# Eighteen instead of sixteen expert weight slots, and GpSimd's transfers on SyncE's and ScalarE's queues

## The chip, the core and the metric

The kernel runs on one core of a Trainium2 chip. The metric is the device time of one execution in microseconds; a run gives one such time, and the median of several runs is compared. A profiled execution of the same program gives the rows that are read below. In those rows PE is TensorE, PEld its weight loads, ACT is ScalarE, DVE is VectorE, POOL is GpSimd and SP is SyncE, which only issues transfers. A name with a q behind it (SPq, ACTq) is an engine's instruction queue, where transfers are issued.

## What is computed

A sequence of 256 tokens of width 1024 goes through one block (attention over a pooled and a rotary branch, a gated feed-forward with a short convolution) and then through a second block of two layers. Each of these layers has a mixer (latent attention beside sparse attention), a layer norm, and a mixture of 16 experts, of which each token takes two in one group:

```python
for l in range(DEPTH_2):                       # 2 layers
    mix = hybrid_mixer(x, w_in[l], ..., w_o[l], pos, slopes, n_keep)
    x = layer_norm(ALPHA * x + mix, ln1_g[l], ln1_b[l])
    ffn = grouped_moe(x, router_w, router_bias, w_gate[l], w_up[l], w_down[l])
    x = layer_norm(ALPHA * x + ffn, ln2_g[l], ln2_b[l])
...
hg = jnp.einsum('nd,edf->nef', xt, w_gate)     # 16 experts, 1024 x 512 each
hu = jnp.einsum('nd,edf->nef', xt, w_up)
act = jax.nn.silu(hg) * hu * gates[:, :, None]
out = jnp.einsum('nef,efd->nd', act, w_down)   # 512 x 1024 each
```

All weights are float32. Those of one layer's experts are 16 times three matrices of 2 MB, about 100 MB in a layer, and each is read once.

## The kernel before

**The expert stage.** Each expert's three matrices are cut into six slabs of 1 MB (128 partitions x 2048 floats): two halves of the gate matrix, two of the up matrix, two of the down matrix. A layer has 96 slabs, numbered m = 0 to 95 in the order in which TensorE uses them. Slab m goes to slot m modulo 16, and the 16 slots (`moe_slots`, L386 to L390) are memory that other stages use too: slot 0 is `wide_b`, slots 1 to 3 the three buffers of the raw weight ring (`raw`), slot 4 `attention_slot`, slot 5 a part of `proj`, slots 6, 7 and 9 to 12 the six buffers of the split-weight rings (`moe_w`), slot 8 `xn`, slots 13 and 14 `q_t` and `k_t`, slot 15 `wide_a`. The trace names slabs by these memories.

SyncE issues the slabs in the order of m (`moe_load`, L550). A slab below 16 waits until its memory is free of the mixer's data: slot 0 for the semaphore `turned_a`, `raw` for the splits of the output weights, and so on. Slot 15 is filled by ScalarE (L1136), since the first layer norm's gain and shift lie in `wide_a` until they are used. A slab from 16 on waits for `moe_used`, which counts the slabs that TensorE is done with: slab m waits until slab m - 16 has been used.

TensorE's order in an expert step e is: raise (gate and up of expert e, two halves of four chunks, L2492 and L2493), turn the activations of expert e - 1, a gather for a later group while e is below 12, scatter expert e - 2 (L2524), lower expert e - 1 (L2501). `moe_used` rises by two after each half of a raise and by one after each half of a lowering.

**Between the layers.** When a layer's slabs are issued, SyncE issues the first three slabs of the next layer's input projection into `raw` (L590 to L592), each as soon as the last expert slab in its buffer has been used: `last_in_slot(RAW_SLOT + i) + 1`. ScalarE splits the first of them into its high part (L726) *before* it copies out the last expert's result (L1147 to L1149), and VectorE takes the low part (L1183). After the copy come ScalarE's second split and the squares of the layer norm (L785); the third split comes behind the turned rows of x (L797).

**GpSimd's transfers.** GpSimd issues eleven transfers of its own: router weights and biases at the start (L639, L640), a table of gains by columns once the first block is done (L647), and in each layer gain and shift of the first norm (L634, L635, into `wide_a`, after `turned_a`) and of the second (L712, 4 KB each, into `value`).

Of the kernel before, what the change touches and what calls it, by code (L numbers as in the profile page):

```python
# [33 lines left out]
P = 128  # L34
# [35 lines left out]
SLOTS = 64  # L70
# [36 lines left out]
MOE_SLOTS = 16  # L107
# [7 lines left out]
def first_down(e):  # L115
# [53 lines left out]
SEMAPHORES += """late_own late_in late_hot late_gathered late_xg late_raised late_silu late_gated  # L169
 late_turned late_act late_map late_lowered late_high late_out""".split()  # L170
# [61 lines left out]
def build(nc, A, out):  # L232

    ctx = ExitStack()
    with ctx:
# [64 lines left out]
        hot_gate = sb("hot_gate", [P, 2, HALVES, P])  # L300

# [85 lines left out]
        moe_slots = [wide_b[:]] + [raw[:, i, :] for i in range(RING)]  # L387
# [3 lines left out]
        RAW_SLOT, ATTENTION_SLOT, FIRST_RING, XN_SLOT, RING_SLOT, QK_SLOT, GAIN_SLOT = 1, 1 + RING, 6, 8, 9, 13, 15  # L391
        LATE_SLOTS = (0, FIRST_RING, FIRST_RING + 1, QK_SLOT, QK_SLOT + 1, XN_SLOT)
# [97 lines left out]
        def _(sp):  # L490
# [41 lines left out]
            for layer in range(LAYERS):  # L532
# [6 lines left out]
                load(b + L_IN_C, rows_of(w, 0, DC, D + 512, IN2 - D - 512))  # L539
                for i in range(2):  # L540
                    load(b + L_QUP + i, rows_of(A["w_q_up_2"][layer], 0, QC, 4 * MLA_D * i, 4 * MLA_D))
# [8 lines left out]
                def moe_load(m, src):  # L550
                    dst = moe_slots[m % MOE_SLOTS].rearrange("p (k n) -> p k n", k=src.shape[1])
                    if m == 0:
                        sp.wait_ge(S["turned_a"], 8 * (layer + 1))
                    elif m < ATTENTION_SLOT:
                        sp.wait_ge(S["lo_done"], b + L_O + 1 + m)
                    elif m < FIRST_RING:
                        sp.wait_ge(S["weighted"], 2 * HEADS * (2 * layer + 3))
                    elif m < XN_SLOT:
                        sp.wait_ge(S["slab_used"], b + L_O + 1)
                    elif m == XN_SLOT:  # L560
                        sp.wait_ge(S["heads_turned"], 4 * (layer + 1))
                    elif m < QK_SLOT:
                        sp.wait_ge(S["slab_used"], b + L_O + 2 + (m - RING_SLOT) // 2)
                    elif m < GAIN_SLOT:
                        sp.wait_ge(S["slab_used"], b + L_O + 4)
                    elif m == GAIN_SLOT:
                        return
                    elif m >= MOE_SLOTS:
                        moe_wait(sp, layer, "moe_used", m - MOE_SLOTS + 1)
                    sp.dma_start(dst, src).then_inc(S[f"moe_in{m % MOE_SLOTS}"], 16)  # L570

                for e in range(EXPERTS + 1):
                    if e < EXPERTS:
                        for h in range(2):
                            moe_load(first_pair(e) + 2 * h, gate_w[e, h])
                            if e == 0 and h == 0:
                                load(b + L_O + 3, rows_of(A["w_o_2"][layer], 6, 2, 0, D))
# [26 lines left out]
        def _(pool):  # L604
# [27 lines left out]
            def load_ln(gain, shift):  # L632

                pool.dma_start(ln_gb[:, 0, :], gain.partition_broadcast(P)).then_inc(S["ln_in"], 16)  # L634
                pool.dma_start(ln_gb[:, 1, :], shift.partition_broadcast(P)).then_inc(S["ln_in"], 16)  # L635

            for i in range(HALVES):
                root(1, i)
            pool.dma_start(router_w[:], A["router_w_2"].rearrange("(k p) e -> p k e", p=P)).then_inc(S["router_in"], 16)  # L639
            pool.dma_start(router_b[:], A["router_bias_2"].partition_broadcast(P)).then_inc(S["router_in"], 16)  # L640
# [3 lines left out]
            for layer in range(LAYERS):  # L644
                if layer == 0:
                    pool.wait_ge(S["x_updated"], 8)
                    pool.dma_start(conv[:].rearrange("p t c -> p (t c)")[:, 0:GAIN_COLUMNS], A["gain_columns"]).then_inc(S["columns_in"], 16)  # L647
# [42 lines left out]
                w.next("turned_a", 8)  # L690
                load_ln(A["ln1_g_2"][layer], A["ln1_b_2"][layer])
# [18 lines left out]
                moe_wait(pool, layer, "moe_hot_ready", 1)  # L710
                for row, src in zip(gain_rows, (A["ln2_g_2"][layer], A["ln2_b_2"][layer])):
                    pool.dma_start(row, src.unsqueeze(0)).then_inc(S["ln_in"], 16)  # L712
# [5 lines left out]
        def _(act):  # L718
# [49 lines left out]
            def table_params():  # L768
# [3 lines left out]
                act.dma_start(w_pool, A["w_pool"][0].rearrange("g c d -> c g d")).then_inc(S["tables_in"], 16)  # L772

# [192 lines left out]
            for layer in range(LAYERS):  # L966
# [165 lines left out]
                for e in range(EXPERTS):  # L1132
                    silu(e)
                    if e == 0:
                        act.wait_ge(S["ln_scaled"], 2 * HALVES * layer + HALVES)
                        act.dma_start(wide_a[:].rearrange("p (k n) -> p k n", k=2),  # L1136
                                      A["w_down_2"][layer].rearrange("e (p h k) n -> e h p k n", p=P, h=2)[1, 1])\
                            .then_inc(S[f"moe_in{GAIN_SLOT}"], 16)
                    if e:
                        turned_copied(e - 1)  # L1140
# [10 lines left out]
                def late_expert(e, t):  # L1151
                    act.wait_ge(S["late_gathered"], t + 1)
                    for c in range(DC):
                        ins = with_gains(xg[:, 0, 0, c, :], bank[0][:, SLOTS * c:SLOTS * (c + 1)], c)
                    ins.then_inc(S["late_xg"], 1)
                    act.wait_ge(S["late_raised"], t + 1)
                    nc.scalar.activation(silu_e, bank[1][0:SLOTS, :], ACT.Silu).then_inc(S["late_silu"], 1)
                    act.wait_ge(S["late_turned"], t + 1)
                    nc.scalar.copy(act_t[:, 0], bank[3][:, 0:SEQ].rearrange("p (c s) -> p c s", s=SLOTS))\
                        .then_inc(S["late_act"], 1)  # L1160
# [3 lines left out]
                        .then_inc(S["late_high"], 1)  # L1164
# [10 lines left out]
        def _(dve):  # L1175
# [221 lines left out]
            def experts(layer, earlier):  # L1397
# [87 lines left out]
                def late_expert(e, t):  # L1485
# [14 lines left out]
                    dve.wait_ge(S["late_silu"], t + 1)  # L1500
                    tt(act_out(act_e), by_slab(bank[1][SLOTS:P, :]), by_slab(silu_e), ALU.mult).then_inc(S["late_gated"], 1)
                    dve.wait_ge(S["late_act"], t + 1)
                    map_of(0).then_inc(S["late_map"], 1)
                    dve.wait_ge(S["late_map"], t + 1)
                    dve.wait_ge(S["late_high"], t + 1)
# [435 lines left out]
        def _(pe):  # L1941
# [326 lines left out]
            for layer in range(LAYERS):  # L2268
# [333 lines left out]
                def late_expert(e, t):  # L2602
# [10 lines left out]
                    pe.wait_ge(S["late_xg"], t + 1)  # L2613
# [10 lines left out]
                    pe.wait_ge(S["late_act"], t + 1)  # L2624
# [34 lines left out]
```

## Time and profile before

| | before |
|---|---|
| median of 3 runs | 1139.15 us (1138.63 to 1141.77) |
| span of the profiled execution | 1140.9 us |
| TensorE busy / VectorE / ScalarE / GpSimd | 95% / 50% / 38% / 8% |
| mean granted clock of TensorE | 0.974 of full |
| moved | 294.60 MB, 258 GB/s over the span |

The busy shares are means over stages with different limits, so the rows are read by stage. In the page's strip of 40 slices the transfer rate is 420 to 423 GB/s in slices 20 to 26 and 33 to 39, the two expert stages, and between 53 and 284 GB/s in most of the others. The chain of waits follows the work that ended last back through time; a piece of it that is a DMA is time in which TensorE's next instruction waited for a transfer.

### The profile page before, as it was taken

Reading aid. Unit: us, or ns where it says so; the run is one execution under the profiler, and the core shown is the slowest. Engines: PE = TensorE matmul, PEld = TensorE weight load, DVE = VectorE, ACT = ScalarE, POOL = GpSimd, SP = SyncE. Lnnn points to the kernel's source line nnn. Section 1 sums busy time; section 2 is a strip of 40 time slices with the busy share of each in tenths; the row PEclk is TensorE's granted clock in tenths of the full one; section 3 lists DMA queues with packets and bytes.
Section 4 is the critical chain, followed back from the end, with each engine's and each line's share of the span. In section 5 each row is a group of like instructions: output and inputs, shape, how many; then the busy total and the mean of one; then the engine's idle time right before and its main releaser. Section 6 shows DMA issues by size and latency. Waiting matters only on the chain.

```text
span 1140.9 us, 16233 instructions
## 1 busy us (share of the span) xinstructions
PE 1086.8 (95%) x6227; PEld 747.9 (66%) x6232; DVE 566.0 (50%) x1082; ACT 438.5 (38%) x797; POOL 92.1 (8%) x120
## 2 busy tenths in 40 slices
PE   7999998999999999899999999889989999999985
PEld 5898988999998788785344443358868744444332
DVE  4764376767667557748222222274685742222224
ACT  5345454555455345643112221143574521121111
POOL 2200000000000112520000000010252000000000
PEclk9999999999999998899999999999989999999998
DMA  8843255565564433357999999943242999999993
GB/s 284 272 147 117 75 169 173 176 197 171 186 205 163 140 125 118 112 193 322 423 420 420 421 421 420 419 164 119 108 151 89 389 371 420 420 421 421 420 420 128
DMA packets 81717, 294.60 MB, mean 258 GB/s; under 512 B 7268, under 2 KB 40402, under 8 KB 56946
## 3 DMA queue, kind: packets, MB, share of 16 engines
q1 hardware_dynamic: 79168, 287.20, 65.9%
q10 hardware_dynamic: 1682, 4.27, 1.0%
q0 software_dynamic: 800, 2.22, 0.5%
q8 instruction: 44, 0.72, 0.3%
q14 instruction: 23, 0.19, 0.0%
HBM read 292.62 MB, written 1.05 MB: 257 GB/s over the span
## 4 chain that ended last, share of the span: by engine, by line
PE 83%; DVE 6%; DMA 5%; ACT 3%; issue 2%; SPq 0%; ACTq 0%; DVEq 0%; POOL 0%
PE bank L2492 17%; PE bank L2501 9%; PE bank L2021 8%; PE bank L2023 7%; PE bank L2022 7%; DMA moe_w<-in_w_up 5%; PE bank L2082 4%; PE bank L2084 4%; PE bank L2083 4%; PE bank L1946 4%; PE bank L2524 3%; PE bank L2116 3%; PE bank L2479 2%; PE bank L2100 2%; PE bank L2137 1%
## 5 line engine op out<-in xcount | busy, mean ns | idle before, releaser
L1183 DVE TENSOR_TENSOR lo<-raw,hi 128x2048 fp32r<-128x2048 f32 (+3 forms) x78 | 167.0, 2147 | 62.6 <-ACT hi L726 62.3
L726 ACT CAST hi<-raw 128x2048 fp32r<-128x2048 f32 (+3 forms) x78 | 139.5, 1795 | 59.7 <-PE bank L2023 57.3
L1424 DVE TENSOR_TENSOR proj<-bank,proj 64x512 f32<-64x512 f32 x32 | 34.7, 1085 | 197.8 <-PE bank L2514 195.4
L2082 PE MATMUL bank<-xs,hi 128*128 128x256 f32 x448 | 128.5, 287 | 3.6 <-DVE xs L1213 1.5
L2021 PE MATMUL bank<-hi,xs 128*128 128x512 f32 (+2 forms) x312 | 125.0, 401 | 6.9 <-DVE xs L1217 3.7
L2083 PE MATMUL bank<-xs,hi 128*128 128x256 f32 x448 | 127.4, 284 | 0.0
L2084 PE MATMUL bank<-xs,lo 128*128 128x256 f32 x448 | 127.4, 284 | 0.0
L2023 PE MATMUL bank<-lo,xs 128*128 128x512 f32 (+2 forms) x312 | 118.4, 380 | 0.0
L2022 PE MATMUL bank<-hi,xs 128*128 128x512 f32 (+2 forms) x312 | 118.3, 379 | 0.0
L1114 ACT ACTIVATE proj<-bank 64x512 f32<-64x512 f32 x32 | 18.9, 590 | 204.7 <-PE bank L2493 204.7
L2082 PEld LDWEIGHTS bank<-xs,hi 128*128 128x128 f32 x448 | 86.6, 193 | 5.0 <-issue 3.5
L2492 PE MATMUL bank<-moe_w,xg 128*64 128x512 f32 x192 | 85.7, 592 | 2.6 <-DMA moe_w<-in_w_up 2.6
L2083 PEld LDWEIGHTS bank<-xs,hi 128*128 128x128 f32 x448 | 86.7, 194 | 0.4
L2084 PEld LDWEIGHTS bank<-xs,lo 128*128 128x128 f32 x448 | 86.6, 193 | 0.0
L2493 PE MATMUL bank<-moe_w,xg 128*64 128x512 f32 x192 | 85.5, 593 | 0.0
L1442 DVE SCALAR_TENSOR_TENSOR expert_out<-bank,slot_gate,expert_out 128x512 fp32r<-128x512 f32 x32 | 24.0, 751 | 116.2 <-ACT expert_out L1126 116.2
L615 POOL TENSOR_TENSOR stat<-stat,power 128x1 f32<-128x1 f32 (+2 forms) x15 | 16.6, 1106 | 709.6 <-DVE stat L1905 440.8
L2021 PEld LDWEIGHTS bank<-hi,xs 128*128 128x128 f32 x312 | 59.9, 192 | 16.8 <-DVE lo L1522 3.9
L1126 ACT ACTIVATE expert_out<-bank,slot_gate 128x512 fp32r<-128x512 f32 x32 | 22.0, 687 | 119.2 <-PE bank L2501 119.2
L2023 PEld LDWEIGHTS bank<-lo,xs 128*128 128x128 f32 x312 | 59.8, 192 | 10.7
L2022 PEld LDWEIGHTS bank<-hi,xs 128*128 128x128 f32 x312 | 60.1, 193 | 8.8
L2492 PEld LDWEIGHTS bank<-moe_w,xg 128*64 128x64 f32 x192 | 26.1, 137 | 57.7 <-issue 57.7
(303 smaller groups left out, 2180.0 us busy)
## 6 DMA issues: line engine op xcount, KB each, us to landing
raw<-in_w_up SPq DMA_DIRECT2D x40, 1024.0 KB, 5.2
raw<-in_w_in SPq DMA_DIRECT2D x28, 1024.0 KB, 5.3
moe_w<-in_w_gate SPq DMA_DIRECT2D x24, 1024.0 KB, 19.2
moe_w<-in_w_up SPq DMA_DIRECT2D x24, 1024.0 KB, 20.6
moe_w<-in_w_down SPq DMA_DIRECT2D x24, 1024.0 KB, 20.5
raw<-in_w_down SPq DMA_DIRECT2D x19, 1024.0 KB, 5.1
raw<-in_w_gate SPq DMA_DIRECT2D x10, 1024.0 KB, 16.2
raw<-in_w_o SPq DMA_DIRECT2D x8, 1024.0 KB, 5.0
```

The source lines that it names most:

```text
L726: nc.scalar.copy(high(n)[:, 0:size], raw[:, n % RING, 0:size]).then_inc(S["hi_done"], 1)
L1183: tt(low(n)[:, 0:size], raw[:, n % RING, 0:size], high(n)[:, 0:size].bitcast(F32), ALU.subtract).then_inc(S["lo_done"], 1)
L1946: return nc.tensor.transpose(dst, src, ident[0:src.shape[0], 0:src.shape[0]])
L2021: mm(out_, lhs_hi, rhs_hi, start=first, stop=False)
L2022: mm(out_, lhs_lo, rhs_hi, start=False, stop=False)
L2023: return mm(out_, lhs_hi, rhs_lo, start=False, stop=last)
L2082: mm(dst, wh[:, k, col], x_hi, start=k == 0, stop=False)
L2083: mm(dst, wh[:, k, col], x_lo, start=False, stop=False)
L2084: ins = mm(dst, wl[:, k, col], x_hi, start=False, stop=k == k_chunks - 1)
L2492: mm(to[0:SLOTS, :], rows_[:, kk, :], gate[:, k, :], start=kk == 0, stop=kk == DC - 1)
L2493: ins = mm(to[SLOTS:P, :], rows_[:, kk, :], up[:, k, :], start=kk == 0, stop=kk == DC - 1)
L2501: ins = mm(bank[2][SLOTS * c:SLOTS * (c + 1), :], act[:, kk, :], down[:, k, 512 * c:512 * (c + 1)], start=kk == 0, stop=kk == 3)
```

## The change

Two slots are added in front of the others, `early_w`, 16 KB in each partition. This memory is free because the scratch space for GpSimd's transfers shrinks to 1 KB (`dynamic_dma_scratch_size=1024`) and GpSimd issues no transfer any more. All other slots move up by two: slot 2 is `wide_b`, 3 to 5 are `raw`, 6 is `attention_slot`, 7 a part of `proj`, 8, 9 and 11 to 14 are `moe_w`, 10 is `xn`, 15 and 16 are `q_t` and `k_t`, 17 is `wide_a`. The slab that ScalarE loads into `wide_a` is now the up matrix's first half of expert 3, no longer a slab of expert 1's down matrix. The two new slots are filled as soon as SyncE comes to them; in the second layer they wait until the first layer's last slab in them has been used.

GpSimd's transfers go elsewhere: the router's to ScalarE behind its tables, the table of gains to SyncE behind the last slab of the first layer's input projection, the first norm's gain and shift to SyncE behind `turned_a`, the second norm's to ScalarE behind the load of `wide_a`. The semaphores for a second pass over full experts are merged to make room for two new ones; with these inputs that pass doesn't run.

```diff
-MOE_SLOTS = 16
+MOE_SLOTS = 18
...
+        early_w = sb("early_w", [P, 2, SLAB])
...
-        moe_slots = [wide_b[:]] + [raw[:, i, :] for i in range(RING)]
+        moe_slots = [early_w[:, i, :] for i in range(2)] + [wide_b[:]] + [raw[:, i, :] for i in range(RING)]
...
-        RAW_SLOT, ATTENTION_SLOT, FIRST_RING, XN_SLOT, RING_SLOT, QK_SLOT, GAIN_SLOT = 1, 1 + RING, 6, 8, 9, 13, 15
+        KEYS_SLOT, RAW_SLOT, ATTENTION_SLOT, FIRST_RING, XN_SLOT, RING_SLOT, QK_SLOT, GAIN_SLOT = 2, 3, 3 + RING, 8, 10, 11, 15, 17
...
                 load(b + L_IN_C, rows_of(w, 0, DC, D + 512, IN2 - D - 512))
+                if layer == 0:
+                    sp.wait_ge(S["x_updated"], 8)
+                    sp.dma_start(conv[:]...[:, 0:GAIN_COLUMNS], A["gain_columns"]).then_inc(S["columns_in"], 16)
...
-                    if m == 0:
+                    if m < KEYS_SLOT:
+                        if layer:
+                            moe_wait(sp, layer - 1, "moe_used", last_in_slot(m) + 1)
+                    elif m == KEYS_SLOT:
                         sp.wait_ge(S["turned_a"], 8 * (layer + 1))
+                        for row, param in enumerate((A["ln1_g_2"][layer], A["ln1_b_2"][layer])):
+                            sp.dma_start(ln_gb[:, row, :], param.partition_broadcast(P)).then_inc(S["ln_in"], 16)
...
+                act.dma_start(router_w[:], A["router_w_2"].rearrange("(k p) e -> p k e", p=P)).then_inc(S["router_in"], 16)
+                act.dma_start(router_b[:], A["router_bias_2"].partition_broadcast(P)).then_inc(S["router_in"], 16)
...
+                        for row, src in zip(gain_rows, (A["ln2_g_2"][layer], A["ln2_b_2"][layer])):
+                            act.dma_start(row, src.unsqueeze(0)).then_inc(S["ln_in"], 16)
...
-    nc = _bacc.Bacc("TRN2", target_bir_lowering=False, num_devices=1)
+    nc = _bacc.Bacc("TRN2", target_bir_lowering=False, num_devices=1, dynamic_dma_scratch_size=1024)
```

Two places show how the order of SyncE's transfers moves. The first is where a layer turns from the mixer's weights to the experts'. `in_w_o` are the output weights of the mixer, `in_w_gate` and `in_w_up` slabs of experts; in brackets is what the transfer waits for. Before:

```order
L496 DMA raw<-in_w_o 128x2x1024 [waits lo_done] x3
L570 DMA wide_b<-in_w_gate 128x2048 [waits turned_a]
L496 DMA raw<-in_w_o 128x2x1024 [waits lo_done]
L570 DMA raw<-in_w_up 128x2048 [waits lo_done]
L570 DMA raw<-in_w_gate 128x2048 [waits lo_done]
```

And with the change:

```order
L498 DMA raw<-in_w_o 128x2x1024 [waits lo_done] x3
L580 DMA early_w<-in_w_gate 128x2048
L580 DMA early_w<-in_w_up 128x2048
L563 DMA wide_a<-in_ln_g 128x1024 [waits turned_a]
L563 DMA wide_a<-in_ln_b 128x1024
L580 DMA wide_b<-in_w_gate 128x2048
L498 DMA raw<-in_w_o 128x2x1024 [waits lo_done]
L580 DMA raw<-in_w_up 128x2048 [waits lo_done]
```

Two expert slabs now stand in front of the wait for `turned_a`, and the norm's two transfers between that wait and `wide_b`.

The second place is the end of the first layer's slabs, where SyncE turns to the next layer's input projection (`raw<-in_w_in`). Before:

```order
L570 DMA moe_w<-in_w_up 128x2048 [waits moe_used]
L570 DMA moe_w<-in_w_down 128x2048 [waits moe_used]
L570 DMA q_t<-in_w_down 128x2048 [waits moe_used]
L570 DMA k_t<-in_w_down 128x2048 [waits moe_used]
L570 DMA wide_a<-in_w_down 128x2048 [waits moe_used]
L496 DMA raw<-in_w_in 128x2x1024 [waits lo_done,moe_used] x3
```

And with the change:

```order
L580 DMA wide_a<-in_w_up 128x2048 [waits moe_used]
L580 DMA early_w<-in_w_gate 128x2048 [waits moe_used]
L580 DMA early_w<-in_w_up 128x2048 [waits moe_used]
L580 DMA wide_b<-in_w_down 128x2048 [waits moe_used]
L580 DMA raw<-in_w_down 128x2048 [waits moe_used] x3
L498 DMA raw<-in_w_in 128x2x1024 [waits lo_done,moe_used] x3
```

The layer's last three slabs (93 to 95) now lie in the `raw` buffers themselves, into which the next layer's first three weights go; before they lay in `q_t`, `k_t` and `wide_a`.

## Rows read from the trace of the kernel before

**Rows 1.** The page, part 4: shares of the chain by engine.

```profile
PE 83%; DVE 6%; DMA 5%; ACT 3%; issue 2%; SPq 0%; ACTq 0%; DVEq 0%; POOL 0%
```

**Rows 2.** Windows of 20 us: busy time per engine, granted clock, DMA share, GB/s.

```profile
540.00:560.00 20.00, 20.00 (x101) 7.56 (x100) 4.42 (x9) 4.25 (x8) 0.00 (x0) 1.00 1.01 424
...
720.00:740.00 20.00, 17.72 (x92) 6.75 (x92) 5.04 (x9) 2.59 (x5) 0.00 (x0) 1.00 1.01 419
```

**Rows 3.** The chain in order of time: start us, length us, what.

```profile
695.85 3.58 PE bank L2501 x16
...
704.09 26.96 DMA moe_w<-in_w_up
...
736.58 3.61 PE bank L2501 x16
...
1075.01 3.58 PE bank L2501 x16
...
1083.71 26.33 DMA moe_w<-in_w_up
...
1115.56 3.61 PE bank L2501 x16
```

**Rows 4.** Lowering L2501 and raising L2492, 683 to 735 us: ns, starts, idle before.

```profile
L2501 PE MATMUL bank<-raw,act_t x8: 592/592/592, 709.7 to 711.0; 128*64 128x512 f32 x8
...
  DMA moe_w<-in_w_up: 2.3, 2
  DMA proj<-in_w_up: 1.2, 1
```

**Rows 5.** Timeline of SP, first layer: start us, length us, queue, line, transfer.

```profile
414.54 13.96 SPq L496 DMA_DIRECT2D raw<-in_w_o  x3
444.38 0.34 SPq L570 DMA_DIRECT2D wide_b<-in_w_gate  x1
...
515.72 0.43 SPq L570 DMA_DIRECT2D k_t<-in_w_down  x1
535.48 0.33 SPq L570 DMA_DIRECT2D wide_b<-in_w_gate  x1
...
704.09 2.13 SPq L570 DMA_DIRECT2D moe_w<-in_w_up  x1
```

**Rows 6.** Timeline of ACT around the first layer's end; in brackets idle before, releaser.

```profile
743.65 1.90 ACT L726 CAST hi<-raw 128x2048 fp32r<-128x2048 f32 x1 [2.32 <-DMA raw<-in_w_in]
...
746.67 0.69 ACT L1126 ACTIVATE expert_out<-bank,slot_gate 128x512 fp32r<-128x512 f32 x1 [1.12 <-PE bank L2501]
...
751.97 1.15 ACT L785 ACTIVATE proj<-x,stat 128x1024 f32<-128x1024 f32 x1 [2.82 <-DVE stat L1898]
...
761.51 1.95 ACT L726 CAST hi<-raw 128x2048 fp32r<-128x2048 f32 x1
```

**Rows 7.** Transfer issues at 385 to 400 and 455 to 465 us: median to landing.

```profile
raw<-in_w_in SPq DMA_DIRECT2D x1, 1024.0 KB, 5.2
...
raw<-in_w_o SPq DMA_DIRECT2D x1, 1024.0 KB, 4.9
```

**Rows 8.** ACT's timeline at 38 to 44 and at 539 us; GpSimd's router transfer to landing.

```profile
38.57 0.47 ACTq L772 DMA_DIRECT2D bias_h<-in_w_pool  x1
...
43.12 1.92 ACT L726 CAST hi<-raw 128x2048 fp32r<-128x2048 f32 x1 [2.61 <-PE bank L2023]
...
538.93 0.36 ACTq L1136 DMA_DIRECT2D wide_a<-in_w_down  x1
...
router_w<-in_router_w POOLq DMA_DIRECT2D x1, 64.0 KB, 6.5
```

**Rows 9.** Windows of 2 us: busy time per engine, granted clock, DMA share, GB/s.

```profile
448.00:450.00 2.00, 1.72 (x7) 1.32 (x8) 1.76 (x11) 1.70 (x9) 0.00 (x0) 0.50 0.98 403
...
746.00:748.00 2.00, 0.62 (x4) 0.00 (x0) 0.60 (x1) 1.33 (x2) 0.00 (x0) 1.00 0.53 213
...
756.00:758.00 2.00, 2.00 (x6) 0.73 (x5) 2.00 (x4) 0.00 (x0) 0.00 (x0) 0.50 0.04 8
```

More of the change, by code:

```diff
@@ L168 @@
 SEMAPHORES += list(MOE_COUNTS)
-SEMAPHORES += """late_own late_in late_hot late_gathered late_xg late_raised late_silu late_gated
- late_turned late_act late_map late_lowered late_high late_out""".split()
+SEMAPHORES += """late_own late_in late_hot late_gathered late_scalar late_raised late_gated
+ late_turned late_map late_lowered late_out""".split()
+LATE_XG, LATE_SILU, LATE_ACT, LATE_HIGH, LATE_SCALAR = 1, 2, 3, 4, 4
 def constants():
@@ L575, in _ @@
                             moe_load(first_pair(e) + 2 * h, gate_w[e, h])
-                            if e == 0 and h == 0:
+                            if first_pair(e) + 2 * h == KEYS_SLOT:
                                 load(b + L_O + 3, rows_of(A["w_o_2"][layer], 6, 2, 0, D))
@@ L688, in _ @@
                 w.skip("rope_summed", 2)
-                w.next("turned_a", 8)
-                load_ln(A["ln1_g_2"][layer], A["ln1_b_2"][layer])
                 for n in range(layer_base(layer) + L_O, layer_base(layer) + L_O + 4):
@@ L709, in _ @@
                 nc.gpsimd.tensor_tensor(route_pairs[0], route_pairs[0], route_pairs[1], ALU.add).then_inc(S["ranked"], 1)
-                moe_wait(pool, layer, "moe_hot_ready", 1)
-                for row, src in zip(gain_rows, (A["ln2_g_2"][layer], A["ln2_b_2"][layer])):
-                    pool.dma_start(row, src.unsqueeze(0)).then_inc(S["ln_in"], 16)
                 for i in range(HALVES):
@@ L1135, in _ @@
                         act.wait_ge(S["ln_scaled"], 2 * HALVES * layer + HALVES)
-                        act.dma_start(wide_a[:].rearrange("p (k n) -> p k n", k=2),
-                                      A["w_down_2"][layer].rearrange("e (p h k) n -> e h p k n", p=P, h=2)[1, 1])\
+                        act.dma_start(wide_a[:].rearrange("p (k n) -> p k n", k=4),
+                                      A["w_up_2"][layer].rearrange("e (p h k) n -> e h p k n", p=P, h=2)[3, 0])\
                             .then_inc(S[f"moe_in{GAIN_SLOT}"], 16)
+                        for row, src in zip(gain_rows, (A["ln2_g_2"][layer], A["ln2_b_2"][layer])):
+                            act.dma_start(row, src.unsqueeze(0)).then_inc(S["ln_in"], 16)
                     if e:
@@ L2623, in late_expert @@
                     ins.then_inc(S["late_turned"], 1)
[L2624 removed]
+                    pe.wait_ge(S["late_scalar"], t * LATE_SCALAR + LATE_ACT)
                     for h in range(2):
```

27 lines of the change are left out of this document (11 added, 16 removed).

## The prediction, made before the result was known

> **What bounds the kernel now.** I read the chain's shares first: TensorE holds most of the end-setting path, and transfers hold 5% of it [rows 1]. A wait for transfers that TensorE could escape is therefore small, and the question is where it lies. The windows tell: through both expert stages the transfers run at about 420 GB/s with the DMA share at 1.0, while TensorE is busy all the time at the start of the stage (20.00 of 20 us at 540) and only 17.72 of 20 at 720 [rows 2]. So the stage begins limited by TensorE, with a stock of slabs in the slots, and ends limited by the transfers, when the stock is used up. A slab of 1.049 MB takes 1.049 / 0.421 = 2.49 us, an expert's six 14.9 us, and TensorE's step is shorter than that, as follows.
>
> Now the size of the wait. In the chain, lowering in step e = 12 ends at 695.85 + 3.58 = 699.43 us, and the one in step 13 ends at 711.0 + 0.59 = 711.59 [rows 3, 4]: 12.16 us for a step without a gather and without a wait. The lowering in step 15 ends at 736.58 + 3.61 = 740.19 [rows 3]. Three steps should have taken 36.5 us and took 40.76, so the first layer loses 4.3 us to late slabs. In the second layer the same two ends are 1078.59 and 1119.17 [rows 3], 40.58 us, which is 4.1 us lost. The view by line names the releasers in the first layer: waits of 2.3 and 1.2 us for `moe_w<-in_w_up` and `proj<-in_w_up` [rows 4]. That is 3.5 us, less than 4.3, because the end of a matmul in front of a wait is modelled and covers part of it; I take the differences of times.
>
> **Two more slots.** The two new slabs are issued right behind the output weights, whose issues end at 414.54 + 13.96 = 428.5 us; the next transfer of that queue comes at 444.38 [rows 5], and two slabs take 5 us, so they land in a gap. They delay nobody: what follows them waits for `turned_a` anyhow. The first slab that needs a used slot is issued at 535.48, when TensorE is done with half a raise, and the last of those in front of it was issued at 515.72 [rows 5]. In the order with the change, slab 18 waits for the same count of `moe_used` as slab 16 did. From 535 us on the stream never stops, so it starts at the same moment with two slabs less to bring: every later slab lands 2 x 2.49 = 5.0 us earlier. The last slab that TensorE waited for landed at 704.09 + 26.96 = 731.05 us [rows 3] and would land at 726.1. TensorE without any wait would come to it 4.3 us earlier than now, so the lead exceeds the loss, by 0.7 us in the first layer and 0.9 in the second. Gain: 4.3 + 4.1 = 8.4 us. The bounds are 7 us (if the margin of 0.7 isn't quite there in both) and 8.4, since more lead than loss gives nothing.
>
> One rule speaks of that rate. The stage's rows show 419 to 424 GB/s [rows 2]. The Trainium skill, DMA: Bandwidth & Descriptors, section Bandwidth, says that between HBM and SBUF the HBM side binds at some 358 GB/s for a core. The trace doesn't agree, so the measurement stands. By the page's figure two slabs would, as an estimate, be worth 5.9 us of lead, and the margin would be 1.6 us instead of 0.7.
>
> **What the shifted slots cost.** This is the term against the change. SyncE loads the next layer's first weights into `raw` once the last slab in each buffer is used. With 16 slots these were slabs 81 to 83, long used; in the trace the load is already queued, lands at 743.65, and ScalarE's split takes 1.90 us and is over before TensorE releases the copy of the last expert's result at 746.67 [rows 6]. With 18 slots the buffers hold slabs 93, 94 and 95. The first load then goes out only after the lowering in step 15 (which is expert 14's), at 740.19 in the old clock. I call that moment T. By then the queue is empty, since slab 95 has landed, so the load takes what a lone load takes, 4.9 to 5.2 us [rows 7]; the split takes 1.9, and a tenth or two go for the semaphores: ScalarE is free at T + 7.0 to 7.4. TensorE releases the copy at 746.67 - 740.19 = T + 6.5 [rows 3, 6]. The split stands in front of that copy in ScalarE's order, and behind the copy are VectorE's part, the last scatter, the sum with x and the whole layer norm. So the path gets longer by 0.5 to 0.9 us; I take 0.8. It happens once, as nothing follows the second layer.
>
> The second load waits for slab 94, half a lowering before the end of expert 15's, so about T + 4.7; it lands at T + 9.9 and is split by T + 11.9. Behind it are the squares, which begin at 751.97 = T + 11.8 now [rows 6] and T + 12.6 with the delay: just covered, by 0.7 us. If it isn't covered, each microsecond of lateness costs one. The third load lands near T + 12, and its split isn't due before 761.51 = T + 21.3 [rows 6]. Bounds of the whole term: 0.5 to 2.
>
> **The moved transfers.** GpSimd waits most of the time and gains nothing for the path. The first norm's 1 MB now stands in front of `wide_b` in SyncE's queue; `wide_b` is wanted only in the expert stage, and the output weights behind it wait for a split that comes later still. On ScalarE two small issues stand behind the load of `wide_a` at 538.93 [rows 8], each some 0.4 us; the copies behind them are for a group wanted three experts later. The router's transfers follow ScalarE's tables: an issue there takes 0.47 us at 38.57, and ScalarE's next split starts at 43.12 after 2.6 us of idling for TensorE [rows 8]. So 0 for all of them. Upper bound: the router's weights took 6.5 us to land [rows 8]; if they held up a slab of the second set by that long, beyond the 2.6 us and the slab ahead in the ring, about 1 us.
>
> There a rule makes a difference. The row shows 64 KB in 6.5 us [rows 8]. The Trainium skill, DMA: Bandwidth & Descriptors, section Specifications, puts the smallest piece for full rate at 512 bytes, and the router's rows are pieces of 64 bytes. The trace agrees that 64 KB in 6.5 us is slow. By that rule the bound of 1 us is the nearer one, and the sum would be 1 us higher; without it the pieces were as slow in GpSimd's queue, at a time when TensorE was no less dependent on weights, and I stay with 0.
>
> **Sum.** 1140.9 - 8.4 + 0.8 = 1133.3 us in terms of the profiled span. That span lies 1.75 us above the median of the runs, 1139.15, and inside their spread. Against the median the forecast is 1139.15 - 7.6 = **1131.5 us**, 0.7% faster. About 0.3% (3.4 us) is what a measurement of this kernel can tell from no change.
>
> **Rivals.**
> 1. *The shifted slots cost more.* If the first load lands later than a lone one, or the second split runs into the squares, the first layer gives its 4.3 us back, and the second layer's 4.1 remain: 1139.15 - 4.1 = 1135.1. For it: two splits and one copy on ScalarE now hang on transfers that nothing hides. Against it: the queue is empty then, and lone loads take 5 us everywhere.
> 2. *The change doesn't give the lead.* If the stream starts later by what is loaded earlier, or the slots aren't what limits it, the stage ends as now and only the 0.8 us remain: 1140. For it: an issue takes 2.13 us late in the stage [rows 5], so it is the queue that holds SyncE there, not the slots. Against it: a full queue means that the transfers are the limit, and two slabs less is then worth two slabs.
> 3. *Slower, by the clock.* TensorE pauses in front of the last scatter of the first layer (0.62 us busy in 746 to 748), and the clock stands at half from before 756 until 758 [rows 9]; half is the lower of its two levels, 1.2 of 2.4 GHz. The pause now gets 0.8 us longer. If the low clock then reaches into the next layer's projection, every microsecond there costs half of one. At 448 the clock is low too, after a like pause [rows 9]. To eat 7.6 us it has to last 15 us of dense work, and 22 us to be 0.3% slower than before: 1143 or more. Against it: the stretch now is about 4 us and lies in filler work. The Trainium skill, TensorE: Matmul & The Clock Gate, section HAM oscillation, says that waits for transfers between bursts drop the clock again and again, and every burst starts slow. The trace doesn't bear that out here, since the waits at 720 to 740 left the clock at 1.00 [rows 2].
>
> **How the numbers follow.** Forecast 0.72, first rival 0.15, second 0.08, third 0.05. The low end is the full 8.4 us without the price and about 1 us of scatter between runs, 1129.5; the high end takes in the first rival and as much scatter, 1136.2; that leaves out some 0.15. Faster by over 0.3% (below 1135.7): the forecast and two thirds of the first rival, with a little of the forecast lost to scatter, 0.80. Within 0.3%: the rest of these and the second rival, 0.15. Slower: 0.05.
>
> **What would show it.** In the changed profile the steps 13 to 15 of both layers should each take 12.2 us with no wait of the raising matmuls for a transfer, and the expert stage should end in TensorE's pieces of the chain alone. The first split for layer two should be released by a lone load of about 5 us and end 0.5 to 0.9 us after the copy could have begun. The stretch up to 535 us should be unchanged. I am wrong if waits for `in_w_up` remain, if the time from the last lowering to the next layer's first product grows by over 2 us, or if the first 60 us grow.

## The result and the profile after

| | before | after |
|---|---|---|
| median, 20 runs each | 1140.82 us (1136.59 to 1144.95) | 1137.55 us (1133.54 to 1141.68) |
| ratio, with 95% interval | | 0.9963 (0.9951 to 0.9975) |
| span of the profiled execution | 1140.9 us | 1133.6 us |
| granted clock in it | 0.974 | 0.976 |

The change makes the kernel 0.37% faster, 3.3 us by the medians. Forecast were 7.6 us and a time of 1131.5; the measured 1137.55 lies above the range's end of 1136.2. The kernel before came out 1.7 us slower over 20 runs than over the three from which the forecast started.

First the part that was to be gained. The shares of the chain, page part 4, in the profile after, answer to [rows 1]:

```profile
PE 87%; DVE 7%; ACT 3%; issue 2%; DMA 1%; SPq 0%; DVEq 0%; POOL 0%; ACTq 0%
```

Transfers fell from 5% of the chain to 1%. The chain in order of time (start us, length us, what) shows where, and answers to [rows 3]; the first five rows are the lowerings of steps 12 to 15 and half of the last one, and the four from 1071.68 are steps 12 to 15 of the second layer:

```profile
692.84 3.58 PE bank L2502 x16
705.03 3.58 PE bank L2502 x16
717.22 3.58 PE bank L2502 x16
729.40 3.61 PE bank L2502 x16
735.85 1.89 PE bank L2502 x8
737.76 3.17 DMA raw<-in_w_in
741.62 2.03 DVE lo L1184
795.99 3.56 PE bank L1947 x18
...
1071.68 3.58 PE bank L2502 x16
1083.87 3.58 PE bank L2502 x16
1096.06 3.58 PE bank L2502 x16
1108.24 3.61 PE bank L2502 x16
1114.70 3.61 PE bank L2502 x16
```

The lowerings follow each other in 12.2 us, three steps in 36.56 us. The two long DMA pieces are gone. What is left of transfers in this stretch is the load for the next layer's projection, 3.17 us in front of VectorE's low part. The windows (busy time per engine, granted clock, DMA share, GB/s) say the same of the stage's end:

```profile
540.00:560.00 20.00, 20.00 (x108) 8.59 (x106) 5.64 (x11) 4.65 (x9) 0.00 (x0) 1.00 1.01 422
720.00:740.00 20.00, 18.52 (x96) 6.83 (x92) 4.00 (x7) 4.28 (x6) 0.00 (x0) 1.00 0.79 302
```

The stage now ends with the transfers done early (share 0.79) and not, as in [rows 2], with the transfers late (1.01).

Now what was to be paid, in ScalarE's timeline at the end of the first layer (in brackets idle before and releaser), against [rows 6]:

```profile
738.43 1.90 ACT L723 CAST hi<-raw 128x2048 fp32r<-128x2048 f32 x1 [4.28 <-DMA raw<-in_w_in]
740.24 0.68 ACT L1125 ACTIVATE expert_out<-bank,slot_gate 128x512 fp32r<-128x512 f32 x1
742.74 1.90 ACT L723 CAST hi<-raw 128x2048 fp32r<-128x2048 f32 x1 [1.82 <-issue]
745.53 1.15 ACT L784 ACTIVATE proj<-x,stat 128x1024 f32<-128x1024 f32 x1 [0.89 <-DVE stat L1899]
```

The copy now starts as soon as the split ends, and without an idle entry; before, ScalarE idled for TensorE in front of it. TensorE's timeline says how late that is (start us, length us; the same brackets):

```profile
737.54 1.89 PE L2502 MATMUL bank<-raw,act_t 128*64 128x512 f32 x8
741.85 1.19 PE L2525 MATMUL bank<-expert_out,slot_to_token 64*128 64x512 f32 x8 [2.42 <-DVE expert_out L1443]
...
743.95 1.99 PE L2637 MATMUL bank<-value,const 1*128 1x512 f32 x8
745.87 3.22 PE L2138 MATMUL bank<-zeros 128*128 128x512 bf16 x14
...
754.47 0.58 PE L2022 MATMUL bank<-hi,xs 128*128 128x512 f32 x1 [0.69 <-DVE xs L1214]
```

and the same place in the kernel before:

```profile
744.74 1.89 PE L2501 MATMUL bank<-wide_a,act_t 128*64 128x512 f32 x8
748.29 1.19 PE L2524 MATMUL bank<-expert_out,slot_to_token 64*128 64x512 f32 x8 [1.67 <-DVE expert_out L1442]
...
750.39 3.25 PE L2636 MATMUL bank<-value,const 1*128 1x512 f32 x8
753.58 4.89 PE L2137 MATMUL bank<-zeros 128*128 128x512 bf16 x14
```

The pause in front of the last scatter went from 1.67 to 2.42 us, 0.75 longer, as forecast. But the same two pieces show something else. Before, the eight matmuls of L2636, which spread the second norm's gain and shift over the partitions, take 3.25 us, and the fourteen fillers (matmuls of zeros, L2137) 4.89; after, they take 1.99 and 3.22. The windows of 2 us in the kernel before (busy time per engine, granted clock, DMA share, GB/s) keep the two apart:

```profile
750.00:752.00 2.00, 2.00 (x8) 0.84 (x6) 1.90 (x8) 0.03 (x1) 0.00 (x0) 1.00 0.19 25
752.00:754.00 2.00, 2.00 (x7) 0.58 (x5) 1.90 (x8) 1.52 (x3) 0.06 (x1) 1.00 0.97 362
754.00:756.00 2.00, 2.00 (x8) 0.77 (x7) 1.93 (x5) 0.94 (x2) 1.05 (x2) 0.66 0.34 137
```

The eight matmuls ran at full clock; they took longer because most of them came one after the other, where after the change they come two at a time. On the fillers lay TensorE's low clock (half, 1.2 GHz), and after the change it doesn't. The windows tell where it went in the changed kernel:

```profile
754.00:756.00 2.00, 1.53 (x4) 1.26 (x5) 2.00 (x4) 2.00 (x4) 1.44 (x2) 0.67 0.00 0
756.00:758.00 2.00, 2.00 (x6) 1.51 (x6) 2.00 (x2) 0.79 (x1) 0.00 (x0) 0.50 0.00 0
...
792.00:794.00 2.00, 2.00 (x13) 2.00 (x12) 0.21 (x1) 0.00 (x0) 0.00 (x0) 0.56 0.66 127
794.00:796.00 2.00, 2.00 (x11) 2.00 (x11) 0.00 (x0) 0.00 (x0) 0.00 (x0) 0.50 0.96 393
796.00:798.00 2.00, 2.00 (x11) 2.00 (x11) 0.73 (x4) 1.04 (x3) 1.44 (x7) 0.50 0.05 12
```

The first product of layer 2 stands at 754.47, so half clock now covers about 3.4 us at the projection's start and 3.6 us at its end (795.80). In the kernel before, the first stretch ends before the projection ([rows 9]) and the second begins as the projection ends:

```profile
798.00:800.00 2.00, 2.00 (x16) 2.00 (x16) 0.44 (x3) 0.00 (x0) 0.00 (x0) 0.75 0.79 301
800.00:802.00 2.00, 2.00 (x11) 2.00 (x11) 0.79 (x3) 1.54 (x4) 1.94 (x8) 0.50 0.50 203
```

That price was not in the sum. To compare kernels stage by stage I take differences between TensorE's pieces in each trace. "Steps 13 to 15" runs from lowering end to lowering end. "Tail" runs from the end of the layer's last lowering to the first product of the next layer: 754.47 - (737.54 + 1.89) = 15.04 after. "Projection" runs from there to the turns behind it (L1947). All are of the first layer's end unless layer 2 is named:

| trace | steps 13-15 | layer 2 | tail | projection | tail + projection |
|---|---|---|---|---|---|
| before | 40.73 | 40.57 | 14.49 | 38.18 | 52.67 |
| before, a second trace | 40.73 | 40.65 | 14.48 | 38.36 | 52.84 |
| after | 36.56 | 36.56 | 15.04 | 41.33 | 56.37 |
| after, a second trace | 36.55 | 36.56 | 19.02 | 38.76 | 57.78 |

Gained: 40.73 + 40.57 - 2 x 36.56 = 8.2 us. Lost: 3.7 us in the one pair, 4.9 in the other. The prediction's sign for a failed price was a tail longer by over 2 us; the first pair has 0.55 and 4.54 is in the second, so in the first trace the loss lay behind the place that the sign watched. The spans' difference of 7.3 us has 3.0 more in it that are no effect of the change: the first layer's lowerings begin at 548.95 before and at 545.92 after, and the second trace of the kernel before passes the first layer's mixer, where most of this lies, in 131.74 us instead of 135.30. The first 60 us, the prediction's other sign, did not grow beyond what two traces of one kernel differ by (TensorE's 201st matmul starts at 53.3 and 52.0 us before, at 53.0 and 54.2 after).

### The profile page after: what moved, and what is told of

The parts are those of the page before. It is cut to its first block, busy times and chain, and to the rows that moved or that the text cites. A ratio compares the mean times of both kernels' runs of the same rounds, so it can differ in the third digit from the quotient of the medians.

```text
span 1133.6 us, 16238 instructions
## 1 busy us (share of the span) xinstructions
PE 1084.4 (96%) x6232; PEld 747.4 (66%) x6232; DVE 565.5 (50%) x1082; ACT 438.5 (39%) x797; POOL 85.0 (7%) x109
## 3 DMA queue, kind: packets, MB, share of 16 engines
HBM read 292.62 MB, written 1.05 MB: 259 GB/s over the span
## 4 chain that ended last, share of the span: by engine, by line
PE 87%; DVE 7%; ACT 3%; issue 2%; DMA 1%; SPq 0%; DVEq 0%; POOL 0%; ACTq 0%
PE bank L2493 19%; PE bank L2502 10%; PE bank L2022 8%; PE bank L2024 8%; PE bank L2023 8%; PE bank L2083 4%; PE bank L2085 4%; PE bank L2084 4%; PE bank L1947 4%; PE bank L2525 3%; PE bank L2117 3%; PE bank L2480 2%; PE bank L2101 2%; PE bank L2205 1%; PE bank L2515 1%
## 5 line engine op out<-in xcount | busy, mean ns | idle before, releaser
L2494 PE MATMUL bank<-moe_w,xg 128*64 128x512 f32 x160 | 70.3, 593 | 0.0
L1659 DVE SCALAR_TENSOR_TENSOR proj<-bank,conv,proj 128x255 f32<-128x255 f32 (+1 forms) x88 | 38.5, 478 | 48.1 <-ACT proj L943 45.2
L2502 PE MATMUL bank<-moe_w,act_t 128*64 128x512 f32 x240 | 55.9, 601 | 0.0
```

The lines of the kernel that those rows point to most:

```text
L2494: ins = mm(to[SLOTS:P, :], rows_[:, kk, :], up[:, k, :], start=kk == 0, stop=kk == DC - 1)
L2502: ins = mm(bank[2][SLOTS * c:SLOTS * (c + 1), :], act[:, kk, :], down[:, k, 512 * c:512 * (c + 1)], start=kk == 0, stop=kk == 3)
```

## The experiments

**The changed kernel once more**, on the chip of the next runs, with a second trace. All ratios from here on are to the kernel before on the same chip.

> The changed kernel once more, for a second trace. Three theories for why the runs show some 4 us of the 7.6. Clock: the gain in the two expert stages (8.2 us between the lowering of step 12 and that of step 15) and the price before the copy of the last result (about 0.8) are as forecast, and the rest goes to TensorE's low clock, which after the first layer falls into the second layer's input projection; then the stretch from the first product of that projection to the 18 turns behind it is above 40 us here too, against 38.4 before. Moved transfers: some stretch ahead of the first expert stage is longer by about 3 us than before. Tail: the stretch from the lowering in step 15 to the first product of the second layer is 2 us or more longer than the 20.9 before. Time: 3 to 5 us below the kernel before.

Measured: 1137.75 us against 1141.06, ratio 0.9968 (0.9951 to 0.9984); the result repeats. Its trace has the loss in another place: the projection takes 38.76 us and not the 40 that were expected if the clock fell there again, and the tail is longer. TensorE there:

```profile
743.18 1.19 PE L2525 MATMUL bank<-expert_out,slot_to_token 64*128 64x512 f32 x8 [1.89 <-DVE expert_out L1443]
...
745.28 1.55 PE L2637 MATMUL bank<-value,const 1*128 1x512 f32 x3
749.21 3.26 PE L2637 MATMUL bank<-value,const 1*128 1x512 f32 x5 [2.38 <-issue]
...
752.40 5.26 PE L2138 MATMUL bank<-zeros 128*128 128x512 bf16 x14
757.50 1.91 PE L1947 MATMUL bank<-const,x 128*128 128x128 f32 x16
```

The pause in front of the scatter is only 0.22 us longer than before the change here, since the load came sooner. What is new is an idle of 2.38 us in the middle of the L2637 matmuls ("issue": the engine waited for nothing that the profile shows). Behind it three of the last five matmuls and most of the fillers run at half clock, and the turned rows come only after them. So filler at half clock isn't free when it comes late: the tail took 19.02 us.

The idle can be traced further. The page's queue q8, of the kind "instruction", brings 16 KB of the program at a time; the one transfer of it that starts between 746.8 and 746.9 us in this trace (packets, MB, share of 16 engines):

```profile
q8 instruction: 1, 0.02, 60.8%
```

It starts at 746.84, where the idle begins, takes 0.97 us, and TensorE goes on 1.4 us after its end. Five traces have an idle at this place (0.05 to 2.38 us), and in all five TensorE goes on 1.3 to 1.5 us after the end of such a transfer. So TensorE most likely waited for instructions. In the traces where `raw` is free early and no filler stands in the pause, that transfer starts 2.8 to 3.2 us after the last lowering; here it starts 5.5 us after it, amid the late loads into `raw` (DMA share 0.97 to 1.05 from 742 to 748). In the first trace of the changed kernel it came 2.2 us ahead of the lowering's end, and there is no idle. The idle counts, for VectorE has to wait twice for these matmuls:

```profile
749.83 1.41 DVE L1913 SCALAR_TENSOR_TENSOR xn<-x,stat,bank 128x512 f32<-128x512 f32 x2 [1.09 <-PE bank L2637]
752.50 1.41 DVE L1923 SCALAR_TENSOR_TENSOR x<-xn,stat,bank 128x512 f32<-128x512 f32 x2 [1.21 <-PE bank L2637]
```

That late weight loads push the program's transfer back fits the two traces that have it late (the other is that of the price alone, below), but no run changed this alone.

**A second trace of the kernel before**, for the table above.

> The kernel before once more, for a second trace. Clock theory: from the end of the lowering in step 15 to the first 18 turns behind the second layer's input projection it takes 59 to 60 us, as in the first trace, against 63 and 64 us in the two traces of the changed kernel. If the stretch scatters as much here, the difference is chance.

Measured: 1136.86 us, span 1135.1, clock 0.985, tail and projection 52.84. The stretch is steady in the kernel before; the span isn't: 1135.1 and 1140.9 in two traces of one kernel.

**The raw buffers set free.** The layer's last three slabs go to slots 6 to 8, and `raw` takes none of them:

```diff
+def slot_of(m):
+    return m % MOE_SLOTS + (3 if m >= 93 else 0)
...
-                    dst = moe_slots[m % MOE_SLOTS].rearrange("p (k n) -> p k n", k=src.shape[1])
+                    dst = moe_slots[slot_of(m)].rearrange("p (k n) -> p k n", k=src.shape[1])
```

> Eighteen slots, but slabs 93, 94 and 95 go to slots 6, 7 and 8, so that the three raw buffers are free for the next layer's weights some 30 us earlier, as they were before. The price of the shifted slots is gone. Tail theory: the missing 3 to 4 us come back, 7 to 8 us below the kernel before. Clock theory: the copy comes 0.8 us earlier, and the time falls by that and by what the clock loses less in the projection, 1 to 3 us against the changed kernel; the low clock may lie in filler work again, as before the change. Moved-transfers theory: 0.8 us against the changed kernel, no more.

Measured: 1134.45, ratio 0.994 (0.9922 to 0.9958). Mean spans of the runs: 1132.25 us against 1135.4 of the changed kernel, 3.15 less. Tail and projection together take 53.04. The first split starts at 737.71, long before the copy at 741.75, as ScalarE's timeline has it:

```profile
737.71 1.90 ACT L734 CAST hi<-raw 128x2048 fp32r<-128x2048 f32 x1 [1.29 <-DMA raw<-in_w_in]
741.75 0.69 ACT L1136 ACTIVATE expert_out<-bank,slot_gate 128x512 fp32r<-128x512 f32 x1 [2.14 <-PE bank L2513]
```

and its windows have the low clock in the tail, ahead of the first product at 756.72:

```profile
750.00:752.00 2.00, 2.00 (x7) 0.79 (x6) 1.93 (x5) 0.01 (x1) 0.55 (x1) 0.60 0.00 0
752.00:754.00 2.00, 2.00 (x7) 0.79 (x6) 1.90 (x4) 0.00 (x0) 0.00 (x0) 0.55 0.03 8
754.00:756.00 2.00, 1.81 (x17) 1.57 (x15) 0.71 (x2) 0.81 (x2) 1.35 (x3) 1.00 0.00 0
```

So the price of the shifted slots is about 3.2 us, give or take 1.6 by the scatter of twelve runs each, and not 0.8. That is at the upper end of what the theory of the clock had expected (1 to 3). This doesn't say yet whether lateness or clock makes it.

**Filler in the pause.** The slots stay as the change has them, and so does the late split; ten filler matmuls stand in TensorE's pause:

```diff
                 lower_expert(EXPERTS - 1)
+                if layer + 1 < LAYERS:
+                    busy(10, bank[0])
                 scatter_expert(EXPERTS - 1)
```

> The changed kernel with ten products of zeros (2.2 us at full clock) in the pause of TensorE in front of the last scatter of the first layer. Clock theory, in the form that this pause brings the low clock: no low clock in the first 10 us of the second layer's projection, and 1 to 2 us less than the changed kernel. If the idle time after the layer norm's filler brings it, there is no difference. Tail and moved-transfers theories: no difference, or up to 0.3 us more.

Measured: 1132.85, ratio 0.9945 (0.9924 to 0.9967). Tail and projection take 14.73 + 38.02 = 52.74. The load still comes late: the split runs from 738.68 to 740.58, and the copy starts at 740.49, 0.31 us behind the lowering's end (740.18), where the changed kernel had 0.81. But the scatter waits for the filler and no longer for the copy, there is no idle among the matmuls behind it, and the clock in the windows up to 760 is 1.00 throughout; of them

```profile
740.00:742.00 2.00, 2.00 (x11) 0.90 (x10) 0.80 (x2) 1.17 (x2) 0.00 (x0) 1.00 0.86 309
...
754.00:756.00 2.00, 1.31 (x8) 0.95 (x6) 1.93 (x4) 2.00 (x4) 1.89 (x3) 1.00 0.00 0
756.00:758.00 2.00, 2.00 (x11) 1.65 (x10) 2.00 (x2) 1.25 (x1) 0.00 (x0) 1.00 0.00 0
```

The tail is 0.24 us longer than before the change. That is the filler's own length and not the late copy's: the two kernels below that have the filler and an early load have the same tail of 14.73. The rest of the loss is gone, with the load still 0.3 us too late: 1132.85 against 1137.75 us by the medians, 3.9 by the means, more than the 1 to 2 that were expected. Against the first trace of the changed kernel the difference is low clock that lay on the projection; against the second it is the idle and low clock in the tail.

**The same filler in the kernel before**, to see whether filling the pause is a gain of its own.

> The kernel before with the same ten products of zeros in the pause in front of the first layer's last scatter, which is 1.7 us there. If the changed kernel loses its 4 us to a low clock that its own longer pause brings, the filling gains little here: 0 to 1.5 us. If filling that pause is worth 4 us in any kernel, whatever the change did, it is 4 us here too, and the clock is no explanation of what the change lost.

Measured: 1143.08, ratio 1.0021 (1.0005 to 1.0038). It isn't; if anything it costs. In its trace the low clock lies in the projection (0.50 in 760 to 762), which takes 41.52 us, though the pause is filled. Tail and projection take 56.25 us, as much as in the changed kernel, with neither a late load nor a pause. So a filled pause doesn't by itself fix the place of the low clock, and one trace is not enough to say what put it there.

**Both remedies together.**

> Both edits to the changed kernel: slabs 93 to 95 away from the raw buffers, and the pause filled. Clock theory: both edits mend the same loss, so together they give little more than either, 8 to 9 us below the kernel before (the 8.2 of the expert stages and some tenths). If they mended two different losses of 3 to 4 us each, it would be 10 to 12 us.

Measured: 1135.25, ratio 0.9947 (0.9927 to 0.9967), tail and projection 52.74. Two remedies are worth what each is worth alone, so they cure the same loss. But the 8 to 9 us that were expected did not come: it is 6.2 us below the kernel before, so some 2 us of the gain are still missing.

**The price alone.** The kernel before, 16 slots, with its last three slabs put into `raw`:

```diff
+def slot_of(m):
+    return m % MOE_SLOTS - (12 if m >= 93 else 0)
```

> The kernel before, sixteen slots and GpSimd's transfers as they were, but slabs 93, 94 and 95 go to slots 1 to 3, the raw buffers, so that the next layer's first weights come as late as with eighteen slots. This is the price of the shifted slots by itself. By the prediction's sum: 0.8 us slower than before. Clock theory: 0.8 us plus what the low clock costs once it lies outside the filler, 2 to 4 us slower in the mean; in the trace the stretch from the end of the lowering in step 15 to the 18 turns is 62 us or more.

Measured: 1148.46 against 1142.12, ratio 1.0052 (1.0032 to 1.0073), 6.3 us by the medians and more than either reckoning. The trace has 18.54 + 39.16 = 57.70 us for tail and projection, 5.0 more than before, in the same manner as the second trace of the changed kernel:

```profile
746.14 1.21 PE L2535 MATMUL bank<-expert_out,slot_to_token 64*128 64x512 f32 x8 [2.45 <-DVE expert_out L1453]
...
748.26 1.98 PE L2647 MATMUL bank<-value,const 1*128 1x512 f32 x4
751.25 3.56 PE L2647 MATMUL bank<-value,const 1*128 1x512 f32 x4 [1.01 <-issue]
754.74 4.83 PE L2148 MATMUL bank<-zeros 128*128 128x512 bf16 x14
```

The pause is 2.45 us (1.67 before), the eight matmuls of L2647 are split around an idle, the second half of them and most of the fillers are at half clock. The program's transfer is late here too: it starts at 748.99, 5.3 us after the last lowering, and VectorE waits 1.77 us for the matmuls. So in this trace 0.8 us more of waiting in front of one scatter, with what followed, cost about six times its length. The rest of the 6.3 us lies elsewhere: the clock of the runs is lower altogether, 0.972 against 0.977 in the mean.

All thirteen traces together: where `raw` is free early and the pause has no filler, tail and projection take 52.7 to 53.9 us (seven traces); where the load is late and there is no filler, 56.4 to 57.8 (three). With filler it is 52.7 twice and 56.25 once, in the kernel before.

**The moved transfers alone.** 16 slots, all of GpSimd's transfers moved and the scratch at 1 KB, twice:

```diff
-MOE_SLOTS = 18
+MOE_SLOTS = 16
...
-        early_w = sb("early_w", [P, 2, SLAB])
...
-        moe_slots = [early_w[:, i, :] for i in range(2)] + [wide_b[:]] + [raw[:, i, :] for i in range(RING)]
+        moe_slots = [wide_b[:]] + [raw[:, i, :] for i in range(RING)]
```

> Sixteen slots as before, no new memory used; only GpSimd's transfers go to the other queues. Clock theory and tail theory: the same time as before, within 0.2%. Moved-transfers theory: 3 to 4 us slower than before.

> Sixteen slots, only GpSimd's transfers moved, once more, since the first time it was 0.23% slower with an interval that just left out zero, at a mean clock 0.002 lower than that of the runs of before. If the transfers cost time, it is again 1 to 3 us slower, at the same clock too. If it was the clock's scatter, the ratio lies within 0.2% of 1.

Measured: 1.0023 (1.0002 to 1.0043) and 1.0017 (1.0003 to 1.0031), 2.0 and 1.3 us by the medians, 1.2 us in both by the means. The second expectation asked for the same at the same clock. The mean clocks were 0.9756 against 0.9775 of the kernel before, and 0.9762 against 0.9772; among the runs of the kernel before, 0.001 of clock goes with 0.5 to 0.6 us. By that, as an estimate, 0.1 and 0.6 us of the 1.2 are left at the same clock. Steps 13 to 15 take 40.43 and 40.72 us, tail and projection 52.82 and 53.46. The second layer's mixer, from the turns behind the projection to the end of the first lowering, is longer in both (135.34 and 135.04 us against 132.40 and 131.11). But it is as long in the kernel of the price alone, which moves no transfer (135.04), and the changed kernel, which moves them all, has 132.57 and 133.51. So that need not be the transfers either.

**Its two halves**, each in the kernel before: the norms' transfers, then those of the router and the gain columns.

```diff
-                moe_wait(pool, layer, "moe_hot_ready", 1)
-                for row, src in zip(gain_rows, (A["ln2_g_2"][layer], A["ln2_b_2"][layer])):
-                    pool.dma_start(row, src.unsqueeze(0)).then_inc(S["ln_in"], 16)
...
+                        for row, src in zip(gain_rows, (A["ln2_g_2"][layer], A["ln2_b_2"][layer])):
+                            act.dma_start(row, src.unsqueeze(0)).then_inc(S["ln_in"], 16)
```

> Sixteen slots; only the two norms' gains and shifts are moved to SyncE and ScalarE, the router's transfers and the table of gains stay on GpSimd. Moving all of them was 0.2% slower twice. If the norms' transfers are what costs, 1.002 here; if not, 1.000 within 0.0016.

```diff
-            pool.dma_start(router_w[:], A["router_w_2"].rearrange("(k p) e -> p k e", p=P)).then_inc(S["router_in"], 16)
...
+                act.dma_start(router_w[:], A["router_w_2"].rearrange("(k p) e -> p k e", p=P)).then_inc(S["router_in"], 16)
```

> Sixteen slots; only the router's transfers go to ScalarE and the table of gains to SyncE, the norms' stay on GpSimd. If these are what costs, 1.002; if not, 1.000 within 0.0016. If each half gives about 1.001, it can't be told apart.

Measured: 0.999 (0.9967 to 1.0014) and 1.000 (0.9985 to 1.0015). Neither half alone costs anything that can be told. What makes the whole 0.1 to 0.2% slower, a sum of the two below what can be measured, the smaller scratch (which neither half has), or where the clock falls, stays open.

## Why the prediction missed

**Two more slots: held.** The forecast was a gain of 8.4 us, with no wait of the raising matmuls for a transfer, and steps of 12.2 us. The traces show 8.2 us, 12.2 a step and no such wait. The margins of 0.7 and 0.9 us were enough in both layers. That the slots and not SyncE's issues were the limit held too, so the second rival (no lead) is out. The lead was reckoned with the measured rate; the changed kernel's stage ran at 422 GB/s in 540 to 560. The Trainium skill, DMA: Bandwidth & Descriptors, section Bandwidth, gives 358 GB/s, the figure in the prediction, as a core's share when both cores of a pair stream, and 425 GB/s as measured with one core alone. This kernel runs on one core, and its trace agrees with the second figure.

**What the shifted slots cost: this step failed.** Its mechanism is in the first trace to a tenth. With T = 729.40 + 3.61 = 733.01, the first split ends at T + 7.3 (forecast 7.0 to 7.4), the lowering at T + 6.4 (6.5), and the copy is 0.8 us late. The second split starts at T + 9.7 and the squares at T + 12.5 (12.6), so that cover held as well. In the second trace the load was faster and the copy only 0.28 us late. The sum stopped there, at 0.8 us and at most 2, and put what follows the late copy at nothing. Measured are 3.15 us between the changed kernel and the one with `raw` set free, 3.7 to 5.1 us in the traces, and 6.3 us for the price alone. That the late loads make it is shown: taking them away gave 3.15 us, and bringing them into the kernel before cost 6.3. How they make it is read from three traces. In the first of the changed kernel the low clock lies on the projection instead of the filler. In the second, and in the kernel of the price alone, TensorE idles for 2.4 and 1.0 us in front of work that VectorE waits for, and the low clock lies on that work and on filler that then comes too late. How much is the idle's and how much the clock's in the mean of the runs is open.

**The rivals.** The first rival had the right step and a nearer time (1135.1) by the wrong mechanism: it expected a later load or a second split in the way, and neither happened. The second rival's 1140 is as near to 1137.55, and the traces rule it out, so the time alone tells nothing here. The third rival had part of the mechanism, low clock in the next projection, and a chance of 0.05, because it was priced only for the case in which it outweighs the whole gain, with 15 us of low clock. About 7 us of it lay in the projection, in two pieces, and cost 41.33 - 38.18 = 3.15 us; in the second trace it lay in the tail. A rival that can come in any size should have been priced at the size that the rows showed, 4 us of low clock in [rows 9], and put into the sum's range. The argument against that rival was that the waits of [rows 2] left the clock at 1.00; these were waits of another stage, 2.3 and 1.2 us long [rows 4], and said nothing of the tail. The Trainium skill, TensorE: Matmul & The Clock Gate, section HAM oscillation, holds that waits for transfers between bursts lower the clock and that the next burst begins slow. The changed kernel's trace agrees in part: behind the tail's short pauses, which are for VectorE, the projection begins at 0.67 and 0.50. With filler in the pause the same tail has windows with 1.09 to 1.31 us of TensorE's work in 2, and the projection begins at 1.00.

**The moved transfers: 0 was forecast, up to 1 us.** The runs say 1.3 to 2.0 us by the medians for all together, half or more of it along with a lower clock, and nothing for the halves, the router's small pieces among them (1.000). The bound was too low only if all of it is the transfers' own, which isn't shown.

**The base.** 1139.15 us for three runs, 1140.82 for 20. The miss of 1137.55 - 1131.5 = 6.05 us is made up of 1.67 for the base, 2.35 for the price of the slots (3.15 - 0.8), 0.2 for the gain and something between nothing and 2.0 for the moves, 4.2 to 6.2 in all.

Not settled is why the clock falls where it does, and whether the program's transfer is late because of the weight loads. Shown is that late loads into `raw` bring the loss, and that two different edits of the same place take it away.

**A faster version** than both kernels came out of this: 18 slots with the last three slabs kept out of `raw` (0.994), or with filler in the pause (0.9945), some 3 to 5 us below the change as it stands.

## What to carry to other kernels

When slots are handed out by a count modulo their number, changing the number also changes which slab lies last in each buffer; look up what the next stage loads into that buffer, and place the last slabs by hand. A late load in front of a serial stretch is not priced by its lateness alone: look with fine windows where the low clock lies now, and ask what it costs if it moves onto the dense work behind; and look at what else wants the transfers at that moment, the program's own among them. And for an effect of half a per cent, compare stretches between the same two instructions in several traces; the whole spans of two traces differed by 5.8 us for one and the same kernel.

## What the chip showed unexpectedly

The time of a run follows its mean granted clock. Among 29 runs of the kernel before, the spans went from 1143.9 us at 0.971 to 1132.6 us at 0.989, more than any effect studied here.

The clock also falls where TensorE has no pause. At the projection's end TensorE and its weight loads are both busy 2.00 of 2 us, and the clock stands at 0.50 (the windows from 792 after, from 798 before); this is so in all thirteen traces. What runs just before the fall are the projection's last matmuls, 72 columns wide.

The same fourteen fillers took 3.22, 4.89 and 5.26 us in three traces. At full clock they end 0.65 us before VectorE releases the turned rows that follow them; when they run late at half clock, they hold these up.

The program itself comes over the same 16 DMA engines as the weights (queue q8 brings 16 KB of it 44 times in an execution), and an idle that the profile puts down to "issue" can be a wait for it: five such idles, 0.05 to 2.38 us, ended 1.3 to 1.5 us after a transfer of that queue.
